# Units 0 to 3 of a fused two-block network take x times the norm's vector, with the root moved into the rotation's tables

## The diff under test

Units 0 to 3 read a new pair e_hi, e_lo: turned x times norm1's vector, without the root. It is made straight from PSUM, by ScalarE (hi) and VectorE (lo). As the root of a token is common to all features, it is multiplied into the cosine and sine tables (rb) ahead of the rotation. Units 4 and on still read a_hi, a_lo, made later. x and the weights of units 0 and 1 are loaded, rounded and split in halves. The vectors' first group is loaded and turned alone, the other three groups after unit 4. The angles are computed by GpSimd, the first set before the root and the second after it. ScalarE instead of VectorE copies q and k out of PSUM. TensorE spreads the root in the middle of unit 1. There are 4 + 4 filler matmuls in place of 14.

```diff
 # sync: loads
+            for h in range(2):
+                sp.dma_start(x_t[:, :, 512 * h:512 * h + 512], x_rows[:, :, 512 * h:512 * h + 512]).then_inc(x_loaded[h], 16)
+                early(0, h)
+            early(1, 0)
+            early(1, 1)
+            c = EARLY
...
 # gpsimd
+                if n == 0:
+                    plink(nc.gpsimd.tensor_copy(ang_t[:, 0, :], pos_i))
+                    plink(nc.gpsimd.tensor_scalar(ang_t[:, 1, :], ang_t[:, 0, :], const("invf"), None, ALU.mult))
+                r = ang[:, n, :]
+                plink(nc.gpsimd.tensor_scalar(ang_t[:, 2, :], ang_t[:, 1, :], 1 / two_pi, shift, ALU.mult, ALU.add))
+                plink(nc.gpsimd.tensor_scalar(ang_t[:, 2, :], ang_t[:, 2, :], MAGIC, -MAGIC, ALU.add, ALU.add))
+                for cn, base in ((c1, ang_t[:, 1, :]), (c2, r), (c3, r)):
+                    plink(nc.gpsimd.tensor_scalar(ang_t[:, 3, :], ang_t[:, 2, :], -cn, None, ALU.mult))
+                    plink(nc.gpsimd.tensor_tensor(r, base, ang_t[:, 3, :], ALU.add))
+                plink(nc.gpsimd.tensor_scalar(r, r, offset, 3.1415925, ALU.add, ALU.min))
+                nc.gpsimd.tensor_scalar(r, r, -3.1415925, None, ALU.max).then_inc(ang_ready, 1)
+
+            pool.wait_ge(ident_loaded, 16)
+            pool.wait_ge(small_loaded, 16 * N_SMALL)
+            angles(0)
             inverse_root(rstd2[:, :], var2[:, :], 2)
+            angles(1)
 # scalar
+            for k in range(2):
+                early_hi(k)
+            early_w(0, 0)
+            for k in range(2, 6):
+                early_hi(k)
+            early_w(0, 1)
+            for k in range(6, KT):
+                early_hi(k)
+            act.dma_start(pos_i, io["positions"].broadcast_to([P, T])).then_inc(small_loaded, 16)
+            act.dma_start(sink_row[:, :], io["sink_row"]).then_inc(small_loaded, 16)
+            act.dma_start(w2aug[:, :, :].rearrange("p l n -> p (l n)"), io["gate2"]).then_inc(small_loaded, 16)
+            act.dma_start(staged[:, VCOL:4 * VCOL], io["vec_rows"][:, VCOL:4 * VCOL]).then_inc(vecs_loaded, 16)
+            early_w(1, 0)
+            early_w(1, 1)
+            for h in range(2):
+                act.wait_ge(x_loaded[h], 16)
             for t in range(TT):
                 nc.scalar.activation(x_scrap[:, t, :], x_t[:, t, :], ACT.Square,
                                      accum_out=ms2[:, t:t + 1]).then_inc(x_stat, 1)
...
+                nc.scalar.activation(qk_raw[:, 2 * u:2 * u + 2, :], pair2(stream[u % 3][:, :]), ACT.Copy).then_inc(group_evac, 1)
+                if u == 0:
+                    hi(3)
+                    norm_hi()
 # vector
+            for k in range(2):
+                early_lo(k)
+            early_w(0, 0)
+            for k in range(2, 6):
+                early_lo(k)
+            early_w(0, 1)
+            for k in range(6, KT):
+                early_lo(k)
+            early_w(1, 0)
+            early_w(1, 1)
             dve.wait_ge(x_stat, TT)
             V.tensor_scalar(var2[:, :], ms2[:, :], 1 / D, RMS_EPS, ALU.mult, ALU.add).then_inc(var_ready, 1)
+            lo(2)
+            lo(3)
             inv_rms(PS7_N0)
             normalise(0, V1["norm1"])
+            lo(4)
+            lo(5)
             dve.wait_ge(trig_ready, 2)
+            V.tensor_tensor(cos2[:, :], cos2[:, :], rb[:, :], ALU.mult)
+            link(V.tensor_tensor(sin2[:, :], sin2[:, :], rb[:, :], ALU.mult))
...
+                if n == 0:
+                    dve.wait_ge(vecs_turned, 2)
+                    V.tensor_copy(vecs[:, 1:4, :], psm[:, 1, 0:3 * VCOL].rearrange("p (g c) -> p g c", g=3)).then_inc(vecs_ready, 1)
                 lo(u + 2)
 # tensor
+            def early_unit(c, middle=None):
+
+                to, h, l = stream[c], w_hi[c], w_lo[c]
+                for k in range(KT):
+                    if k == 0:
+                        pe.wait_ge(early_w_split, c + 1)
+                    if k == KT // 2:
+                        if middle:
+                            middle()
+                        split_unit(c)
+                    pe.wait_ge(early_split, k + 1)
+                    for f in range(2):
+                        at, n = slice(f * T, f * T + T), slice(f * P, f * P + P)
+                        mm(to[:, at], h[:, k, n], e_hi[:, k, :], k + f == 0, False)
+                        mm(to[:, at], h[:, k, n], e_lo[:, k, :], False, False)
+                        ins = mm(to[:, at], l[:, k, n], e_hi[:, k, :], False, k == KT - 1 and f == 1)
+                end_pass(ins, c)
+
+            def norm_roots():
+
+                pe.wait_ge(rstd_ready, 1)
+                inverse_rms(rstd2)
...
-                if u < 4:
-                    project(u, u, stream[u % 3], a_hi, a_lo, (lambda k: pe.wait_ge(a_split, k + 1)) if u == 0 else None)
+                if u < EARLY:
+                    early_unit(u, norm_roots if u else None)
+                elif u < 4:
+                    project(u, u, stream[u % 3], e_hi, e_lo)
                 else:
+                    if u == 4:
+                        pe.wait_ge(a_split, KT)
+                    if u == 6:
+                        pe.wait_ge(vecs_ready, 2)
```

More of the change, by code:

```diff
@@ L132 @@
 A_AT = {N_IN: 4, N_LRU: 16, N_UP1: 16, N_F: 0, N_L: 16, N_L + 1: 0, N_L + 2: 0, N_L + 3: 16, N_L + 4: 0}
+E_AT = 48
+EARLY = 2
 B_AT = {B_RG: 16, B_RETO: 16, B_OUT: 0, B_MIX: 0}
@@ L238, in build @@
         a_hi, a_lo = a_tiles(N_IN)
+        e_hi, e_lo = operand_pair(b_pair, E_AT)
         raw = [sb(f"raw{s}", [P, KT, UC]) for s in range(NS)]
@@ L339, in build @@
             "psm_full", "psm_free", "ps7_full", "ps7_free", "stat_full"))
[L341 to L345, removed]
+        x_loaded, early_loaded = [sem(f"x_loaded{h}") for h in range(2)], [sem(f"early_loaded{n}") for n in range(2 * EARLY)]
+        early_w_hi, early_w_split, early_hi_ready, early_split = (sem(n) for n in (
+            "early_w_hi", "early_w_split", "early_hi_ready", "early_split"))
+        ident_loaded, first_loaded, vecs_loaded, small_loaded, late_loaded = (sem(n) for n in (
+            "ident_loaded", "first_loaded", "vecs_loaded", "small_loaded", "late_loaded"))
+        x_turned, x_stat, vecs_turned, vecs_ready, out_stored = (sem(n) for n in (
+            "x_turned", "x_stat", "vecs_turned", "vecs_ready", "out_stored"))
+        pool_init, dve_chain, act_chain, pool_chain = (sem(n) for n in ("pool_init", "dve_chain", "act_chain", "pool_chain"))
         x_ready, var_ready, rstd_ready, normed, a_hi_ready, a_split = (sem(n) for n in (
@@ L357, in build @@
             "th_ready", "h_hi_ready", "h_split", "tap_ready", "conv_done", "csq_ready", "cube_ready"))
-        ang_ready, trig_ready, swapped, rot_done, act_gate, lam_arg, lam_exp, lru_conv0, lru_act = (sem(n) for n in (
-            "ang_ready", "trig_ready", "swapped", "rot_done", "act_gate", "lam_arg", "lam_exp", "lru_conv0", "lru_act"))
+        ang_ready, trig_ready, rot_done, act_gate, lam_arg, lam_exp, lru_conv0, lru_act = (sem(n) for n in (
+            "ang_ready", "trig_ready", "rot_done", "act_gate", "lam_arg", "lam_exp", "lru_conv0", "lru_act"))
         o_pair, o_sq, ge_sq, ge_cube, ge_th, ge_done, v_ready, sqrt_done = (sem(n) for n in (
@@ L432, in fill @@
                         sp.wait_ge(w_half_split, POOL_UNITS.index(c - NS) + 1)
-                elif c:
-                    sp.wait_ge(raw_loaded[c - 1], 32)
+                elif c == EARLY:
+                    sp.wait_ge(early_loaded[1], 16)
                 for dst, src in halves(raw[s]):
@@ L463, in interleaved, with early @@
                                   for j in range(2) for g, src in enumerate((first, second))]
-            sp.dma_start(x_t[:, :, :], io["x"][0].rearrange("(t p) d -> p t d", p=P)).then_inc(x_loaded, 16)
             w_in = rows(io["w_in"][0])
-            c = 0
-            for at, m in ((0, 2), (512, 2), (1024, 0), (3072, 4), (4096, 4), (2048, 4)):
+            x_rows = io["x"][0].rearrange("(t p) d -> p t d", p=P)
+            def early(c, h):
+                sp.dma_start(raw[c][:, 4 * h:4 * h + 4, :],
+                             w_in[:, 4 * h:4 * h + 4, UC * c:UC * c + UC]).then_inc(early_loaded[2 * c + h], 16)
+            for h in range(2):
[4 more added lines that the diff above has]
+            c = EARLY
+            for at, m in ((512, 2), (1024, 0), (3072, 4), (4096, 4), (2048, 4)):
                 for i in range(m):
@@ L551, in _ @@
         def _(pool):
-            done = {"root": 0, "head": 0}
+            done = {"root": 0, "head": 0, "chain": 0}
             nc.gpsimd.memset(mhalf[:, :], -0.5).then_inc(pool_init, 1)
@@ L567, in half_lo @@
                 s = c % NS
-                pool.wait_ge(w_hi_ready, c + 1)
+                pool.wait_ge(w_hi_ready, c + 1 - EARLY)
                 nc.gpsimd.tensor_tensor(w_lo[s][:, 4:KT, :], raw[s][:, 4:KT, :], w_hi[s][:, 4:KT, :].bitcast(F32),
@@ L584, in power_heads, with plink, angles @@
```

(80 more changed lines are left out.)

## The program it belongs to

```python
h = rms_norm(x, norm1_w[l])          # x * (mean(x*x) + eps)**-0.5 * norm1_w
proj = h @ w_in[l]
q, k, v, g_ret, x_lru, y_lru, gate_ret, gate_lru = jnp.split(proj, SPLIT_POINTS, axis=-1)
q = rotary(q.reshape(bsz, seq, RET_HEADS, RET_DK), positions)
k = rotary(k.reshape(bsz, seq, RET_HEADS, RET_DK), positions) * (RET_DK ** -0.5)
o = chunkwise_retention(q, k, v.reshape(bsz, seq, RET_HEADS, RET_DV))
...
```

## Baseline

| what | value |
|---|---|
| time, median of 3 (lowest to highest) | 1453.78 us (1449.17 to 1455.01) |
| profiled execution: its own time, its span | 1455.09 us, 1453.1 us |
| TensorE busy | 1429.5 us, 98% of the span |
| VectorE busy | 969.0 us, 67% |
| ScalarE busy | 736.4 us, 51% |
| GpSimd busy | 118.3 us, 8% |
| mean granted TensorE clock | 0.998 |

### Profiler output for the unedited kernel

One profiled execution on the slowest core, in us unless ns is written; L12 is line 12 of the kernel. 1 busy time (PEld: TensorE's weight loads), 2 busy tenths in 40 slices (PEclk: granted clock), 3 DMA queues, 4 the chain that ended last, 5 costly groups with the idle time before them and its releaser, 6 DMA issues. The chain is left out here.

```text
span 1453.1 us, 21334 instructions
## 1 busy us (share of the span) xinstructions
PE 1429.5 (98%) x8888; PEld 1255.9 (86%) x8888; DVE 969.0 (67%) x1165; ACT 736.4 (51%) x936; POOL 118.3 (8%) x115
## 2 busy tenths in 40 slices
PE   7999999999999999999999999999999999999998
PEld 7899999899988788888987888888888898788886
DVE  5868786688864756556886666556665579766644
ACT  5534854556553544446655444454444567544442
POOL 0001000000000200000632000020000035200000
PEclk9999999999999999999999999999999999999999
DMA  7745455666655566455434765557754462466542
GB/s 247 229 138 183 157 190 196 180 183 188 189 194 182 176 222 224 166 183 155 137 103 146 227 192 174 193 155 234 235 184 167 149 179 102 131 203 198 177 159 102
DMA packets 251411, 259.13 MB, mean 178 GB/s; under 512 B 26659, under 2 KB 213428, under 8 KB 251316
## 3 DMA queue, kind: packets, MB, share of 16 engines
q1 hardware_dynamic: 250432, 255.49, 55.6%
q10 hardware_dynamic: 884, 2.28, 0.4%
HBM read 256.69 MB, written 1.05 MB: 177 GB/s over the span
## 5 line engine op out<-in xcount | busy, mean ns | idle before, releaser
L1055 DVE TENSOR_TENSOR w_lo<-raw,w_hi 128x2048 fp32r<-128x2048 f32 (+1 forms) x240 | 541.9, 2261 | 315.3 <-ACT w_hi L655 314.8
L655 ACT ACTIVATE w_hi<-raw 128x2048 fp32r<-128x2048 f32 x240 | 456.2, 1901 | 336.6 <-PE psm L1741 155.9
L1741 PE MATMUL stream<-a_pair,w_hi 128*128 128x256 f32 x2144 | 384.0, 281 | 2.4 <-DVE a_pair L1074 1.5
L1741 PE MATMUL stream<-w_hi,a_pair 128*128 128x512 f32 (+1 forms) x1152 | 360.8, 386 | 4.2 <-DVE w_lo L1055 3.0
L1741 PEld LDWEIGHTS stream<-a_pair,w_hi 128*128 128x128 f32 x2144 | 328.2, 188 | 5.1 <-issue 2.2
L1741 PE MATMUL stream<-a_pair,w_lo 128*128 128x256 f32 x1072 | 299.9, 280 | 0.0
L1741 PEld LDWEIGHTS stream<-w_hi,a_pair 128*128 128x128 f32 x1152 | 214.1, 188 | 49.3 <-DVE w_lo L1055 5.8
L1741 PE MATMUL stream<-w_lo,a_pair 128*128 128x512 f32 (+1 forms) x576 | 220.7, 383 | 0.0
L1741 PEld LDWEIGHTS stream<-a_pair,w_lo 128*128 128x128 f32 x1072 | 201.8, 188 | 0.0
L1741 PE MATMUL psm<-w_hi,h_hi 128*128 128x512 f32 x448 | 175.1, 391 | 0.0
L1741 PE MATMUL psm<-w_hi,h_lo 128*128 128x512 f32 x448 | 174.4, 389 | 0.0
(11 more groups left out here) (281 smaller groups left out, 1386.3 us busy)
## 6 DMA issues: line engine op xcount, KB each, us to landing
raw<-in_ffn_w_up SPq DMA_DIRECT2D x136, 512.0 KB, 5.0
raw<-in_ffn_w_down SPq DMA_DIRECT2D x104, 512.0 KB, 4.4
raw<-in_ffn_w_gate SPq DMA_DIRECT2D x88, 512.0 KB, 4.0
raw<-in_w_in SPq DMA_DIRECT2D x80, 512.0 KB, 4.7
raw<-in_w_out SPq DMA_DIRECT2D x24, 512.0 KB, 4.3
raw<-in_w_ret_o SPq DMA_DIRECT2D x8, 512.0 KB, 4.0
raw<-in_w_lru_o SPq DMA_DIRECT2D x8, 512.0 KB, 4.4
diag<-in_conv_diag SPq DMA_DIRECT2D x8, 512.0 KB, 5.8
```

Of the source, the lines that this page charges most:

```text
L655: nc.scalar.activation(w_hi[s][:, :, 0:n], raw[s][:, :, 0:n], ACT.Copy).then_inc(w_hi_ready, 1)
L1055: V.tensor_tensor(w_lo[s][:, ks, 0:n], raw[s][:, ks, 0:n], w_hi[s][:, ks, 0:n].bitcast(F32), ALU.subtract).then_inc(w_split, 1)
L1741: return nc.tensor.matmul(dst, lhs, rhs, start=start, stop=stop, skip_group_check=True)
```

## A guess before measuring

TensorE was taken to bound the kernel's start and nearly all after; of ten microseconds gained at unit 0 about nine are given back waiting for the root. 1453.8 less 1.5 to 2 gives 1452 us, range 1446.5 to 1457.

## On the chip

The kernel needs nearly the same time, 0.45% more.

| kernel | median, us | ratio to before (95% interval) |
|---|---|---|
| before | 1453.75 (1448.15 to 1455.01, 8 runs) | 1 |
| changed | 1461.30 (1454.76 to 1462.53, 8 runs) | 1.0045 [1.003, 1.0059] |

The changed kernel is slower by 0.45%, 6.5 us by the ratio. Executions of either kernel gather at two levels some 6 us apart, three of the eight above on the lower one for each kernel; level against level the changed kernel is 7.3 us (1455.9 against 1448.6) and 7.7 us (1461.8 against 1454.1) slower, both inside the interval of the ratio. The profiled execution took 1461.88 us, its span is 1460.1 us, 7.0 us over that of before; both profiled executions lie on the upper level.

What follows compares the result with a forecast made beforehand.

Steps and rivals of the forecast that it cites:

- 8 to 9 us together: GpSimd's angles(0): twelve linked 128x256 operations, three additions at 0.99 us each, nine at half to two thirds of that.
- 14 to 16 us: Start of GpSimd's angles(0), once the positions have landed, which are issued after the last operand copy, near 11 us.
- at 8.8 us: Start of the kernel: first split pieces of unit 0 estimated at 8.8 us, with x and weights in halves.
- at 17: TensorE starts unit 1 at 14 us, reaches its middle at 17 and waits there for the root.
- the ten of the forecast: Unit 0, freed of the root, was to end near 13.7 us, 10 us earlier than before.
- the 23 to 25 us forecast: When GpSimd's root, 0.71 us long, comes after angles(0), for TensorE waiting within unit 1.
- 6 to 8: TensorE's idle time in us within unit 1 while waiting for the root.
- 1 us had been taken for the lowered clock: After the idle time in unit 1, TensorE pays about 1 us of lowered clock, as it did before.
- the strongest way to slower: GpSimd chain of 15 us beside busy VectorE, root at 31 us, late rotation stalling units 6 and 8: 1459 us.
- what was freed on VectorE: VectorE's 6 us of angles and its copies of units 0 to 3 are freed, but nothing waited for them.

## Afterwards

### Why the prediction was wrong

The prediction was 1452 us in a range of 1446.5 to 1457, a small gain, with no change beyond 0.5% the likeliest case. The changed kernel took 1461.3 us at the median and 6.5 us more than before by the ratio (1.0045 [1.003, 1.0059]): no more than 0.5%, but on the other side and beyond the range.

**The main cause of the outcome.** TensorE reaches the middle of unit 1 at 21.7 us, 5.3 us earlier than before (27.0 us: unit 0 started at 15.9 and ended near 24.2 us at the lowered clock and with tiles that came one by one, and half a unit is 2.85 us). The two rows of the kernel before with which unit 1 and its second half start:

```profile
24.18 0.40 PE L1741 MATMUL stream<-a_pair,w_hi 128*128 128x256 f32 x2
...
27.03 0.40 PE L1741 MATMUL stream<-a_pair,w_hi 128*128 128x256 f32 x2
```

In the changed kernel it waits 10.5 us there for the root, which GpSimd takes only after the first set of angles. The spread of the root and most of the half unit after it then run at the 1.2 GHz level, and from the root's coming to unit 4 it is 16.2 us, where from the middle of unit 1 to unit 4 it was 14.3 us before, 1.9 us more. 10.5 + 1.9 - 5.3 is 7.1, within rounding the shift of unit 4's start (48.3 against 41.3 us) and of the span (1460.1 against 1453.1 us). With nothing but the root moved ahead of the angles on GpSimd the ratio fell from 1.0045 to 0.9987. With the second set of angles also put ahead of the root it came 9.0 us later still, the wait grew from 10.5 to 20.1 us, and the ratio rose to 1.0111.

**Right: the wait was foreseen, its place and its cause too.** The prediction said that TensorE would stand idle in unit 1 because the root stands behind the first set of angles, angles(0), which cannot start before the positions have landed.

**Wrong, the step that failed: "8 to 9 us together" for the twelve operations of the first set of angles.** They took 14.8 us. The three additions of two tensors had been taken at 0.99 us and took 0.72 us each. The other nine, the conversion among them, had been taken at half to two thirds of 0.99 us, which with the additions adds up to 7.4 to 8.9 us; they took 11.7 us together, 1.30 us each. Of the 6 to 7 us that the estimate fell short, 4.4 us are three operations that met VectorE's splits, 0.9 us are the gaps between the operations, and the rest is their own price: without the meetings the nine come to 0.81 us each. The estimate took an operation with one input for cheaper than one with two on GpSimd. In this trace most are not: undisturbed scalar operations took 0.41 us (multiply and add), 0.85 us (multiply) and 1.09 us (add twice), an addition of two tensors 0.72 us. The Trainium skill, GPSIMD Engine Reference, section 4.1 Engine selection, has one-input operations roughly at line rate and two-input ones about twice as slow as on VectorE. By the first half of that rule the chain would have been short; the traces disagree with it for all but the multiply and add (0.85 to 1.09 us against 0.29 to 0.35 us on VectorE for the same 128x256, and 0.41 against 0.29 us for multiply and add). They come near the second half (0.72 against 0.41 us for VectorE's 128x256 subtraction, 1.8 times).

**The largest part of that miss: three operations met VectorE's splits** (the subtractions that make w_lo). The conversion at 16.56 us took 1.67 us (0.40 us where no split ran beside it, in the kernel with the root first), the multiplications at 21.02 and 23.99 us took 2.08 and 2.77 us. VectorE's rows beside them in the changed kernel:

```profile
19.89 2.49 DVE L1124 TENSOR_TENSOR w_lo<-raw,w_hi 128x2048 fp32r<-128x2048 f32 x1 [1.64 <-ACT w_hi L700]
23.52 2.53 DVE L1124 TENSOR_TENSOR w_lo<-raw,w_hi 128x2048 fp32r<-128x2048 f32 x1 [1.14 <-ACT w_hi L700]
```

The second split ends at 26.05 us, the GpSimd operation that began inside it ends at 26.76 us, 0.71 us later: it looks as if it had stood still until the split was done. The three cost about 4.4 us over their undisturbed times (1.27, and 3.15 over twice the third multiplication's 0.85); by that estimate the chain would have taken 10.4 us without them, still above the forecast. A kernel without the meetings but with the same order was not run. The Trainium skill, SBUF — State Buffer, section "Who interferes with whom", says that a VectorE instruction with two SBUF inputs and a GpSimd instruction that reads SBUF exclude each other; these rows agree.

**Wrong: the start of the chain, "14 to 16 us".** It was 16.56 us. The positions are issued behind operand copies in ScalarE's program, at 12.26 us, not near 11, and GpSimd waits on one count for three small loads, the last of them issued at 13.20 us.

**Wrong as well: unit 0's first split pieces "at 8.8 us", unit 1's middle "at 17".** Unit 0 started at 12.97 us and the middle of unit 1 came at 21.7 us. The vector rows landed at 6.5 us, and TensorE's transposes and fillers, 6.5 us of them without a pause, started only then. ScalarE's function table was loaded behind its wait for the first transposes, ahead of the first operand copy:

```profile
7.88 1.28 ACT L759 ACT_TABLE_LOAD   x1 [7.88 <-PE psm L1930]
9.17 0.84 ACT L759 ACTIVATE b_pair<-psm,vecs 128x256 fp32r<-128x256 f32 x2
```

In the kernel before the same load lay at 1.74 us, inside the wait for x. What the load cost the start is not shown: the first half of unit 0's weights was split by 12.2 us, and TensorE had fillers until 12.97 us. So the early start was worth 5.3 us at the middle of unit 1, not the ten of the forecast. By itself that made the time no longer: TensorE waited there for the root in any case, and the earlier it had come the longer it would have waited. The root was 7 to 9 us later than the 23 to 25 us forecast (TensorE's spread began at 32.15 us), the wait 10.5 us instead of 6 to 8, and the stretch behind it cost 1.9 us more, where 1 us had been taken for the lowered clock.

The prediction had named a GpSimd chain of 15 us, with the root at 31 us and stalls at units 6 and 8, as the strongest way to slower, at 1459 us. Its chain and its root came true nearly as put; the stalls did not come, as from the root on TensorE waits for nothing up to 120 us. The stated range ended at 1457, 2 us short of that case: it was drawn around the estimate for the nine operations, which no row of such an operation supported.

**Right: what was freed on VectorE had no worth by itself.** With the angles put back on VectorE and only the root left on GpSimd the kernel took 0.9985 [0.9972, 0.9998] of the time before, the same within the intervals as with the angles on GpSimd behind the root (0.9987 [0.9972, 1.0002]).

**Not foreseen: what the early start is worth when the wait is gone.** With the root first, TensorE reached unit 4 at 38.3 us, 3.0 us ahead of before and after a wait of 3.1 us for unit 4's split; at the end of unit 7 it was 0.4 us ahead. The granted clock was 0.50 from 38 to 41 us, after that wait, and that took most of what was lost, a wait of 0.7 us at unit 6 a part: GpSimd's second set of angles ended only at 46.2 us, and the cosine table, the rotation and unit 6's split stood behind it. With the angles on VectorE that part was gone (1.8 us ahead at the end of unit 7). So even the best form of this change measured gave about 2 us, 0.15%, and the form with the root first none that the times show.

### What to carry to other kernels

Before work is moved to an idle engine, look at what else that engine does in program order: 0.7 us of work that feeds the bottleneck must stand ahead of 15 us that nothing waits for yet, and swapping the two lines was worth 7 to 8 us here. Price each operation on its new engine from a row of the same operation on that engine, and look at what the other engines do beside it; where there is no row, give the range the width of that ignorance. A start that comes earlier only counts if every later supplier (here the normalised tiles and the next unit's split) can follow, since a gap costs its own length and, as behind the gaps of 10.5 and 3.1 us here, then the lowered clock.

### What the runs showed of the hardware that was not expected

GpSimd's time for a 128x256 scalar operation depends on the operation: in the kernel with the root first, where the rows do not overlap a split, 0.41 us for multiply and add, 0.85 to 1.05 us for a multiplication, 1.08 to 1.13 us for two additions or an addition and a minimum.

The delays between GpSimd and VectorE go both ways, and adding two tensors is hit as well as multiplying one. GpSimd's additions took 0.74 us alone and 2.61 us when they began inside a split; three rows of GpSimd in the kernel with the root first, and VectorE's split beside the last:

```profile
34.02 1.09 POOL L620 TENSOR_SCALAR e<-e 128x256 f32<-128x256 f32 x1
35.19 0.86 POOL L622 TENSOR_SCALAR e<-e 128x256 f32<-128x256 f32 x1
36.13 2.61 POOL L623 TENSOR_TENSOR e<-e 128x256 f32<-128x256 f32 x1
```

```profile
35.85 2.29 DVE L1124 TENSOR_TENSOR w_lo<-raw,w_hi 128x2048 fp32r<-128x2048 f32 x1 [3.12 <-ACT w_hi L700]
```

In the changed kernel VectorE's subtractions of 128x256 took 0.41 us and at three places 0.74 to 0.77 us. Each of these three began inside one of GpSimd's additions of two tensors; two that began inside its multiplications took 0.41 us. With the angles on VectorE all of the separate ones took 0.41 us.

The times of one kernel gather at two levels some 6 us apart. The one profiled execution on the lower level differs from the others in TensorE's pace, at an unchanged granted clock of 1.00. That execution, of the kernel with the root first (1448.26 us), shows 355 matmuls between 300 and 340 us, the profiled one of before 342 (summaries of TensorE's groups, 300 to 380 us, first before, then root first: count | busy, mean ns | idle):

```profile
L1741 PE MATMUL stream<-a_pair,w_hi 128*128 128x256 f32 x454 | 80.2, 280 | 0.0
```

```profile
L1809 PE MATMUL stream<-a_pair,w_hi 128*128 128x256 f32 x472 | 80.4, 276 | 0.0
```

From the end of unit 7 to the first down matmul that execution took 341.5 us; the other four took 347.2 to 347.6 us. The faster pace comes in stretches: in the same execution these matmuls took 276 ns on average from 180 to 200 us and from 280 to 380 us, and 280 ns from 60 to 140 us. In the changed kernel, on the upper level, they took 276 ns from 38 us to unit 4. That all executions of the lower level owe it to such stretches is not shown, and what sets the pace stays open.
